# Level turns ahead of the modulation's picks and products in each slot of the gated scan

**Profile.** How to read it: one execution, slowest core, us unless ns; L and a number is a source line. 1 busy time by engine, 2 the same in 40 slices (tenths; PEclk the granted TensorE clock), 3 DMA queues, 4 the chain that set the end, 5 groups by cost and what they waited for, 6 DMA issues and landing times.

```text
span 3398.2 us, 48606 instructions
## 1 busy us (share of the span) xinstructions
PE 3100.0 (91%) x19880; PEld 2778.1 (82%) x19880; DVE 1564.4 (46%) x3110; ACT 1207.7 (36%) x2466; POOL 175.7 (5%) x138
## 2 busy tenths in 40 slices
PE   6999999979899988969999999999997899999997
PEld 6989999879677787967888898888886788977776
DVE  5555555444555536445546434322324444343333
ACT  3333333443455434334544323121222444332222
POOL 0000000000000020000000020202102000001111
PEclk9999999989899998979999999999998999999999
DMA  5222222222366642211111012121221100022332
GB/s 143 66 75 59 73 60 71 75 78 77 110 188 186 188 146 81 79 58 38 34 49 35 26 35 67 58 75 50 65 60 52 33 26 19 23 82 80 98 90 73
DMA packets 394284, 253.12 MB, mean 74 GB/s; under 512 B 22096, under 2 KB 379600, under 8 KB 394064
## 3 DMA queue, kind: packets, MB, share of 16 engines
q1 hardware_dynamic: 393424, 246.36, 24.7%
q0 software_dynamic: 640, 3.67, 0.3%
HBM read 247.89 MB, written 2.10 MB: 74 GB/s over the span
## 4 chain that ended last, share of the span: by engine, by line
PE 46%; DVE 6%; ACT 2%; issue 2%; DMA 0%; POOLq 0%; POOL 0%; DVEq 0%; SPq 0%; ACTq 0%
PE scores L391 5%; PE scores L393 5%; PE scores L392 5%; PE proj L391 5%; PE proj L393 5%; PE proj L392 5%; PE outp L1721 2%; PE outp L1995 2%; PE scores L1705 1%; PE proj L430 1%; PE tr L391 1%; PE tr L393 1%; PE tr L392 1%; PE outp L391 1%; PE outp L393 1%
## 5 line engine op out<-in xcount | busy, mean ns | idle before, releaser
L391 PE MATMUL proj<-slab_hi,hx_hi 128*128 128x384 f32 (+1 forms) x1640 | 568.4, 347 | 34.2 <-DVE slab_lo L356 17.6
L356 DVE TENSOR_TENSOR slab_lo<-raw,slab_hi 128x1536 fp32r<-128x1536 f32 (+2 forms) x272 | 424.4, 1574 | 346.9 <-ACT slab_hi L349 346.3
L393 PE MATMUL proj<-slab_hi,hx_lo 128*128 128x384 f32 (+1 forms) x1640 | 546.8, 333 | 0.0
L392 PE MATMUL proj<-slab_lo,hx_hi 128*128 128x384 f32 (+1 forms) x1640 | 546.4, 333 | 0.0
L349 ACT ACTIVATE slab_hi<-raw 128x1536 fp32r<-128x1536 f32 (+2 forms) x272 | 348.1, 1306 | 337.9 <-PE scores L393 130.6
L391 PEld LDWEIGHTS proj<-slab_hi,hx_hi 128*128 128x128 f32 x1640 | 316.2, 193 | 37.3 <-DVE slab_lo L356 18.6
L392 PEld LDWEIGHTS proj<-slab_lo,hx_hi 128*128 128x128 f32 x1640 | 316.5, 193 | 0.2
L393 PEld LDWEIGHTS proj<-slab_hi,hx_lo 128*128 128x128 f32 x1640 | 315.1, 192 | 0.0
L391 PE MATMUL proj<-hx_hi,slab_hi 128*128 128x512 f32 x480 | 198.3, 413 | 2.9 <-DVE hx_lo L456 1.8
L393 PE MATMUL proj<-hx_hi,slab_lo 128*128 128x512 f32 x480 | 189.4, 395 | 0.0
L392 PE MATMUL proj<-hx_lo,slab_hi 128*128 128x512 f32 x480 | 189.3, 394 | 0.0
(11 more groups left out here) (554 smaller groups left out, 6682.5 us busy)
## 6 DMA issues: line engine op xcount, KB each, us to landing
raw<-in_ada_w SPq DMA_DIRECT2D x96, 512.0 KB, 4.2
raw<-in_ffn_w SPq DMA_DIRECT2D x176, 256.0 KB, 3.4
raw<-in_w_in_a SPq DMA_DIRECT2D x146, 256.0 KB, 3.6
raw<-in_ffn_w SPq DMA_DIRECT2D x24, 768.0 KB, 5.7
raw<-in_w_in_b SPq DMA_DIRECT2D x50, 256.0 KB, 3.8
raw<-in_w_in_ab SPq DMA_DIRECT2D x48, 256.0 KB, 3.5
raw<-in_w_in_a SPq DMA_DIRECT2D x10, 768.0 KB, 4.6
raw<-in_w_in_b SPq DMA_DIRECT2D x10, 768.0 KB, 4.8
```

The source lines that it names most:

```text
L356: e.tensor_tensor(lo, src, hi.bitcast(F32), ALU.subtract).then_inc(*s_lo.up())
L391: e.matmul(dst, lh, rh, start=first, stop=False)
L392: e.matmul(dst, lh, rl, start=False, stop=False)
L393: return e.matmul(dst, ll, rh, start=False, stop=last)
```

**Old kernel.**

| | us |
|---|---|
| median of 3 runs | 3407.23 |
| the three runs | 3407.25, 3394.0, 3407.23 |
| profiled execution, its own time | 3400.02 |
| span of the profiled execution | 3398.2 |
| TensorE matmul busy | 3100.0 (91%) |
| VectorE busy | 1564.4 (46%) |
| ScalarE busy | 1207.7 (36%) |

**Reference program.**

```python
def gla_chunk_scan(q, k, v, log_f):
    """S_t = diag(f_t) S_{t-1} + k_t^T v_t ; o_t = q_t S_t."""
    ...
    def step(state, inp):
        qt, kt, vt, Gt = inp
        o_inter = jnp.einsum('bhtk,bhkv->bhtv', qt * jnp.exp(Gt), state)
        diff = Gt[:, :, :, None, :] - Gt[:, :, None, :, :]
        decay = jnp.where(causal, jnp.exp(jnp.where(causal, diff, 0.0)), 0.0)
        attn = jnp.einsum('bhtk,bhsk,bhtsk->bhts', qt, kt, decay)
        o_intra = jnp.einsum('bhts,bhsv->bhtv', attn, vt)
        ...
# second block, per layer: one row for x, one for the context
mod_x = jnp.split((jax.nn.silu(c) @ ada_w[layer] + ada_b[layer])[:, None, :], 6, axis=-1)
mod_c = jnp.split(jax.nn.silu(c_ctx) @ ada_w[layer] + ada_b[layer], 6, axis=-1)
```

**Change tried.** In each slot the level turn is issued directly behind the wide product; the pick of the previous block and the modulation product come behind it. No other engine's program is changed.

```diff
                             t = mm3(e, proj_ps[p % 2][:, 0:384], (hx_hi[:, k, ts], hx_lo[:, k, ts]), (wh[:, k, :], wl[:, k, :]), k == 0, k == KD - 1)
                         t.then_inc(*s_prod.up())
-                    if h >= 0:
-                        n = 12 * h + s
-                        if n:
-                            modulation_columns(e, n - 1)
-                        else:
-                            e.wait_ge(*s_pick.at(1))
-                        modulation_rows(e, n)
                     if h >= 0 and s <= LAST:
                         bank = banks[2 + s % 3]
                         q_, k_ = (X[s % 3], X[s % 3]) if s < LAST else (qT[b], kT[b])
...
                         for c in range(NT):
                             t = e.matmul(bank[:, of(c)], k_[:, of(c)], q_[:, of(c)], start=True, stop=True)
                         t.then_inc(*s_lvl.up())
+                    if h >= 0:
+                        n = 12 * h + s
+                        if n:
+                            modulation_columns(e, n - 1)
+                        else:
+                            e.wait_ge(*s_pick.at(1))
+                        modulation_rows(e, n)
                     if h >= 0 and s == 8:
                         e.wait_ge(*s_kx.at(h + 1))
```

**Estimate beforehand.** TensorE, busy nearly throughout the gated scan, was taken as the bound: +5.3 us at head starts, 0 at slot 6's pick, +2 for loads, +7 on 3407.2, so 3413 us with less weight on the last term; range 3398 to 3425.

**Effect.** Slower: a run takes 0.91% more time than it did.

| | before | after |
|---|---|---|
| median, us | 3400.54 (5 runs, 3394.0 to 3407.25) | 3428.69 (5 runs, 3425.28 to 3441.82) |
| ratio | | 1.0091, 95% interval 1.0062 to 1.0121 |
| span of the profiled execution | 3398.2 | 3426.9 |
| first modulation product to last pick | 896.1 to 1252.9: 356.8 | 893.2 to 1283.2: 390.1 |
| from there to the end | 2145.3 | 2143.7 |

The kernel became slower by 0.9%, where 0.2% had been forecast. In the profiled executions all of it lies in the scan, which grew by 33.3 us; the stretch behind it took 1.6 us less. The modulation's first product came 2.9 us earlier than before, although it now stands later in its slot: the unchanged code ahead of the scan took less time in this execution. These three make up the difference of the spans, 28.7 us.

A forecast was written before the change was run, and what follows sets the result against it.

The forecast's parts named there:

- The head start: Slot 0, level turn awaiting X: 0.76 us of pick and modulation products now follow level 0, at seven starts, +5.3 us.
- The clock: Gated scan, TensorE: no instruction added or removed, only idle time counts; the sum has no clock term.
- The load waits: Last product of a head: later copies delay the split freeing a raw buffer; +2 us, up to 0.9 in two or three heads.
- The pick of slot 6: Idle 1.95 us for its row copy; the copy's chain starts at slot 3's modulation product, so the wait moves along: 0.
- The steady slots: Slots of the gated scan: no instruction added or removed, only TensorE's order within a slot changes; its idle time counts.

**Why the prediction was wrong.**

It forecast 3413 us with a range of 3398 to 3425, a loss of about 6 us on the 3407 us then known; the loss was 28 us (3400.5 to 3428.7). Two steps failed: the sum had no term for TensorE's clock, and its term for the load waits, +2 us, was six times too small. The main cause of the measured outcome is in these two parts of like size. TensorE's granted clock fell to the half level 14 times in heads 0 to 6 of the scan instead of 4, which costs about 15 us (an estimate: ten more stretches at 1.5 us), and TensorE waited 12.1 us longer in these heads for the modulation's weight blocks to land. The wait for X, the operand of the level turn, added 4.5 us. These make about 32 of the 33.3 us by which the scan grew.

- **The head start.** The prediction said that in slot 0 the level turn cannot begin before X is there, so that pick and modulation product, 0.76 us, no longer hide in that wait: +5.3 us at seven heads. The wait grew from 1.35 to 2.02 us at six heads and from 0.19 to 0.73 us at head 0, together 4.5 us; the last head had none, as predicted. Right in mechanism, and in size within 0.8 us.
- **The clock.** The prediction counted only idle time; this term was missing. With the stall at a head start grown to 2.02 us, the wide product behind it ran at half clock (matmuls 0.43 us apart, not 0.23) in every one of these heads, and the 1.95 us stall at the pick of slot 6, which before had been followed by a fall in every second head, now was in six of seven. With the order of before in slot 0 alone, the stall was 1.36 us again, four of the 14 stretches were left, and the kernel took 3415.2 us instead of 3428.7. With both stalls filled by 112 throw-away matmuls, none of the 14 was left and the kernel took 3407.7 us, in spite of the added work and an unchanged path to X; of the 27.4 us by which its scan was shorter, 6.5 were load waits that shrank too. So the clock follows the idle time, and it is paid for. The executions do differ in clock by themselves (0.963 to 0.970 over the kernel in 29 runs of the kernel before, 3390.5 to 3412.1 us), but all five runs of the changed kernel lie above these, at 3425.3 us or more. The Trainium skill, "TensorE: Matmul & The Clock Gate", section "What's actually happening", says that half rate is the default and that activity releases it; the runs agree, with 0.54 granted behind a 2.02 us stall and 0.99 over the whole scan once the stalls were filled. Its section "HAM oscillation — how this bites in real kernels" describes a loop that waits for data between short bursts and pays the slow restart each time; the heads of 47 us after the change, 5 us longer than before and with about two slow stretches each, are such a case on a small scale. Its waits are of 3 to 5 us, though, and here stalls of 1.93 to 2.03 us were enough; the measurement decides.
- **The load waits.** The prediction had the mechanism: the modulation product of a slot comes later, so does the copy behind it, the split that frees a raw buffer, and the next load. It gave them +2 us, up to 0.9 us in two or three heads; measured were 2.6 us before and 14.7 us after over heads 0 to 6, 1.8 to 2.3 us in each head. The step that failed is the size. Two things were overlooked. The load that is issued behind the split of slot 7 had no slack before: in head 3 it was issued at 1053.57 and took 3.9 us, and the product in slot 10 that used it ran at 1057.52, after a wait of 0.11 us. And the load itself took longer afterwards: 5.5 us from its issue at 1017.21 in head 2, for a product that waited 2.14 us until 1022.75. Counted back from the moment when TensorE was ready for the product, the load was issued 3.84 us ahead before and 3.40 us ahead after. So 0.44 us of the wait come from the later issue and 1.6 us from the longer load. In both orders two more loads were issued behind it, after 0.4 and 1.2 us before and after 0.4 and 1.0 us now. With the order of before in slot 7 alone, the waits were 4.9 us and the kernel took 3413.5 us instead of 3428.7, so the slot is shown. Why the same 512 KB take 3.9 us in one order and 5.5 us in another is open, and with it the larger part of this term.
- **The pick of slot 6.** The prediction counted no gain there, since the chain behind the copy that the pick waits for starts at the modulation product of slot 3 and moves with it. Right: the wait was 1.95 to 1.96 us in the seven heads before and 1.93 to 1.96 after, and 15.7 against 16.2 us for all picks. With the level turns first in slots 1 to 6 alone, the kernel took 3405.3 us against 3400.0 before, no gain.
- **The steady slots.** A slot without stalls took 3.14 us at full clock in either order (1069.67 to 1072.81 before, 991.33 to 994.47 after), as assumed.

**What to carry to other kernels.**

When work moves out of a stall, count the stall's new length for what it does to TensorE's clock, not only for its own duration: here putting slot 0 back took away 4.5 us of stalls, and 16 us of TensorE's busy time went with them. Work that stands in a wait costs nothing and keeps the clock up: even useless matmuls put into the two stalls took 21 us off the changed kernel, though it stayed 7.6 us slower than the kernel before, where real work stood in one of them. And look at what each moved instruction releases: here moving the product of slot 7 behind 0.9 us of level work delayed a load that had no slack, and the wait came back in each of seven heads, 1.8 to 2.3 us long.

**What the runs showed of the hardware that was not expected.**

- A stall of TensorE of about 2 us in a stretch that is otherwise busy was enough for the half clock, but the length of the stall alone does not settle it: the same 1.96 us stall was followed by a fall in four of seven heads before, in six after the change, and in four again when only the head start's stall was put back to 1.36 us. What else decides it, no run here shows.
- A slow stretch cost about 1.5 us here, up to 6 product matmuls at 0.43 instead of 0.23 us and a few others. Directly read: from the level turn of slot 0 to that of slot 1 it took 4.67 us (983.39 to 988.06) with such a stretch, and 3.14 us per slot without.
- The landing time of a 512 KB load of the modulation lay between 3.6 and 7.8 us in the scans before and after. Issued with no other close by, most took 3.6 to 3.9 us. Three that were issued within 1.04 us took 5.5, 6.8 and 7.7 us in the kernel after; three issued within 1.16 us in the kernel before took 3.9, 6.7 and 7.7 us.
